# Order of the first transfers, the router's banks and the first expert's tokens in a two-layer trunk

### Which function is being tuned?

```python
cond = jax.nn.silu(c)
for layer in range(2):
    mod = (cond @ w_ada[layer] + b_ada[layer])[:, None, :]
    sh_m, sc_m, g_m, sh_f, sc_f, g_f = jnp.split(mod, 6, axis=-1)
    h = x * (1.0 + sc_m) + sh_m                  # x: 256 tokens x 1024
    proj = h @ w_in[layer]                       # then four groups of heads, two with a bias table
    ...
    x = _layernorm(ALPHA * x + (1.0 + g_m) * mix, ln_mix_g[layer], ln_mix_b[layer])
    h = x * (1.0 + sc_f) + sh_f
    f = _swiglu(h, ...) if layer == 0 else _moe(h, ...)
    x = _layernorm(ALPHA * x + (1.0 + g_f) * f, ln_ffn_g[layer], ln_ffn_b[layer])

def _moe(h, w_router, w_gate, w_up, w_down):     # 8 experts, 2 for each token
    logits = (t @ w_router).astype(F32)
    top_val, top_idx = lax.top_k(logits, TOP_K)
    combine = ...                                # softmax of the two, spread over the experts
    for e in range(N_EXPERTS):
        y = y + combine[:, e:e + 1] * _swiglu(t, w_gate[e], w_up[e], w_down[e])
```

### What was edited?

x is issued after four halves of chunks instead of eight, and the small parameters wait for the eighth half instead of the sixth. TensorE turns x after the second chunk, with matmuls on ones between the chunks; ScalarE writes hT of features 0 to 511 after the second chunk and, with VectorE, the rest after the fourth. The large constants are issued later, and TensorE waits for them later. The router's logits and the ranks go to two banks that are free at that time, and VectorE reads them there. For the first expert, the tokens' turning, rounding and rest are done by halves of the features, and the expert's first two weight halves wait for the first half only.

```diff
--- before.py
+++ after.py
@@ -245,8 +245,6 @@
         if l == 0:
             for a in FFN_ADA:
                 ada(*a)
-        else:
-            m(("router",), ("rank",))
     return u
 
 
@@ -475,6 +473,12 @@
         f_a_split = sem("f_a_split")
 
         iota_in = sem("iota_in")
+        router_full = sem("router_full")
+        rank_full = sem("rank_full")
+        rank_in = sem("rank_in")
+        high_first = sem("high_first")
+        low_first = sem("low_first")
+        last_turned = sem("last_turned")
         sel_mask = sem("sel_mask")
         spill_ready = sem("spill_ready")
         sel_ready = sem("sel_ready")
@@ -617,7 +621,7 @@
             sp.dma_start(cond[:], c_in[0].rearrange("(k p) -> p k", p=P),
                          allow_slow_non_contiguous=True).then_inc(cond_in, 16)
             for n, s in enumerate(stream):
-                if n == 2 * len(FIRST_ADA):
+                if n == 4:
                     sp.dma_start(x[:], x_in[0].rearrange("(t p) d -> p t d", p=P)).then_inc(x_landed, 16)
                 if n >= RING:
                     reuse(n)
@@ -661,7 +665,7 @@
 
                 return bass.AP(a.tensor, a.offset, [[0, P], [1, n]])
 
-            landed(pool, 2 * len(FIRST_ADA) - 3)
+            landed(pool, 2 * len(FIRST_ADA) - 1)
             for i, a in enumerate((diff_lam_q1, diff_lam_k1, diff_lam_q2, diff_lam_k2)):
                 load(lamr[:, :, i, :], bass.AP(a.tensor, a.offset, [[0, P], [32, L], [1, 32]]))
             load(sinkb[:], bass.AP(swa_sinks.tensor, swa_sinks.offset, [[0, P], [H, L], [1, H]]))
@@ -862,17 +866,22 @@
             act.dma_start(posi, bass.AP(positions.tensor, positions.offset, [[0, P], [1, T]])).then_inc(pos_in, 16)
             act.dma_start(posc[:], positions.rearrange("(t p) -> p t", p=P),
                           allow_slow_non_contiguous=True).then_inc(pos_in, 16)
+            def first_h(t, ks):
+                for k in ks:
+                    ins = A(hT[:, k, P * t:P * t + P], lg[:, 2 * t + k // 4, P * (k % 4):P * (k % 4) + P], ACT.Identity,
+                            bias=modc[:, 0, 0, 0, k:k + 1], scale=modc[:, 0, 0, 1, k:k + 1])
+                return ins
+
+            ada(0, FIRST_ADA[1])
+            act.wait_ge(misc_free, use_of[("ada", 0, FIRST_ADA[1])] + 1)
+            act.wait_ge(x_turned, 1)
+            for t in range(NT):
+                first_h(t, range(4))
             act.dma_start(cst[:, C_BLK:C_END], consts[:, C_BLK:C_END]).then_inc(rest_in, 16)
-            for c in FIRST_ADA[1:]:
+            for c in FIRST_ADA[2:]:
                 ada(0, c)
             act.wait_ge(misc_free, use_of[("ada", 0, FIRST_ADA[-1])] + 1)
-
-            act.wait_ge(x_turned, 1)
-            for t in range(NT):
-                for k in range(4):
-                    ins = A(hT[:, k, P * t:P * t + P], lg[:, 2 * t, P * k:P * k + P], ACT.Identity,
-                            bias=modc[:, 0, 0, 0, k:k + 1], scale=modc[:, 0, 0, 1, k:k + 1])
-            ins.then_inc(h0_ready, 1)
+            first_h(0, range(4, KC)).then_inc(h0_ready, 1)
 
             def high(i, h):
 
@@ -1043,10 +1052,9 @@
                         if h - F_SPLITS in ADA_PE_AT:
                             ada(*FFN_ADA[ADA_PE_AT[h - F_SPLITS]])
                 else:
-                    b = take(("router",))
-                    A(rt[:, :, 0, :], b[:, 0:NT * E].rearrange("p (t e) -> p t e", t=NT), ACT.Copy).then_inc(misc_free, 1)
-                    b = take(("rank",))
-                    A(rank[:], b[:, 0:(NT + 1) * E].rearrange("p (a e) -> p a e", e=E), ACT.Copy).then_inc(misc_free, 1)
+                    act.wait_ge(rank_full, 1)
+                    act.wait_ge(sel_ready, 1)
+                    A(rank[:], lg[:, 1, 0:(NT + 1) * E].rearrange("p (a e) -> p a e", e=E), ACT.Copy).then_inc(rank_in, 1)
 
                     act.wait_ge(dn_inv, L + 1)
                     A(rt[:, :, 1, :], rt[:, :, 1, :], ACT.Exp).then_inc(dn_rs, 1)
@@ -1064,9 +1072,29 @@
                         act.wait_ge(gat_done, i * 3 + 2)
                         A(h_hi[:], ye.rearrange("p (k s) -> p k s", k=KC), ACT.Copy).then_inc(gat_done, 1)
 
+                    def first_tokens():
+
+                        def turned(k):
+                            return A(ye[:, P * k:P * k + P], lg[:, 2 + k // 4, P * (k % 4):P * (k % 4) + P], ACT.Identity,
+                                     bias=lnm[:, 2, 0, k:k + 1], scale=lnm[:, 2, 1, k:k + 1])
+
+                        rounded = lambda u: A(h_hi[:, 4 * u:4 * u + 4, :],
+                                              ye[:, 512 * u:512 * u + 512].rearrange("p (k s) -> p k s", k=4), ACT.Copy)
+                        act.wait_ge(gat_full, 1)
+                        for k in range(4):
+                            ins = turned(k)
+                        ins.then_inc(gat_done, 1)
+                        act.wait_ge(gat_done, 1)
+                        rounded(0).then_inc(high_first, 1)
+                        act.wait_ge(last_turned, 1)
+                        rounded(1).then_inc(gat_done, 2)
+
                     def start(i, e):
                         for h in range(EARLY_SPLITS if isinstance(i, int) else 0, SPLITS):
                             high(i, h)
+                        if isinstance(i, int):
+                            first_tokens()
+                            return
                         tokens(i, 0)
                         tokens(i, 1)
                         tokens_high(i)
@@ -1230,10 +1258,9 @@
                 ada(0, c)
             dve.wait_ge(x_turned, 1)
             dve.wait_ge(misc_free, use_of[("ada", 0, FIRST_ADA[-1])] + 1)
-            for t in range(NT):
-                for k in range(4, KC):
-                    ins = V.tensor_scalar(hT[:, k, P * t:P * t + P], lg[:, 2 * t + 1, P * (k - 4):P * (k - 3)],
-                                          modc[:, 0, 0, 1, k:k + 1], modc[:, 0, 0, 0, k:k + 1], ALU.mult, ALU.add)
+            for k in range(4, KC):
+                ins = V.tensor_scalar(hT[:, k, P:2 * P], lg[:, 3, P * (k - 4):P * (k - 3)],
+                                      modc[:, 0, 0, 1, k:k + 1], modc[:, 0, 0, 0, k:k + 1], ALU.mult, ALU.add)
             ins.then_inc(h0_ready, 1)
             dve.wait_ge(pos_in, 32)
             dve.wait_ge(rest_in, 16)
@@ -1555,11 +1582,13 @@
                         ins = V.tensor_reduce(token_id[:, t:t + 1], cst[:, C_BEFORE + t * T:C_BEFORE + t * T + T], AX.X, ALU.add)
                     then(ins)
 
-                    dve.wait_ge(misc_free, use_of[("router",)] + 1)
-                    logit, less, top, gt, eq, cum, need = (rt[:, :, n, :] for n in range(7))
+                    dve.wait_ge(router_full, 1)
+                    scored = lambda n: lg[:, n, 0:NT * E].rearrange("p (t e) -> p t e", t=NT)
+                    logit = scored(0)
+                    _, less, top, gt, eq, cum, need = (rt[:, :, n, :] for n in range(7))
                     wide = [P, NT, E]
                     for t in range(NT):
-                        ins = V.max(rt[:, t, 2, :], rt[:, t, 0, :])
+                        ins = V.max(rt[:, t, 2, :], lg[:, 0, E * t:E * t + E])
                     then(ins)
                     V.tensor_tensor(gt, logit, top[:, :, 1:2].to_broadcast(wide), ALU.is_gt)
                     then(V.tensor_tensor(eq, logit, top[:, :, 1:2].to_broadcast(wide), ALU.is_equal))
@@ -1574,8 +1603,8 @@
                     V.tensor_tensor(less, logit, top[:, :, 0:1].to_broadcast(wide), ALU.subtract).then_inc(dn_inv, 1)
 
                     dve.wait_ge(sel_mask, 1)
-                    dve.wait_ge(misc_free, use_of[("rank",)] + 1)
-                    then(V.scalar_tensor_tensor(slots[:, 0], rank[:, 0:NT, :], -UNUSED, gt, ALU.add, ALU.mult))
+                    dve.wait_ge(rank_full, 1)
+                    then(V.scalar_tensor_tensor(slots[:, 0], scored(1), -UNUSED, gt, ALU.add, ALU.mult))
                     then(V.tensor_scalar(slots[:, 0], slots[:, 0], UNUSED, None, ALU.add))
 
                     def weights():
@@ -1591,6 +1620,7 @@
                     def second_tiles():
 
                         then(V.tensor_scalar(slots[:, 1], slots[:, 0], float(P), None, ALU.subtract))
+                        dve.wait_ge(rank_in, 1)
                         over, nth_over, hit, found = (spill[:, n, :] for n in range(4))
                         then(V.tensor_scalar(over, rank[0:1, NT, :], float(P), None, ALU.is_gt))
                         then(V.tensor_tensor_scan(nth_over, ones[0:1, 0:E], over, 0.0, ALU.mult, ALU.add))
@@ -1648,6 +1678,20 @@
                                                   ALU.is_equal, ALU.mult)
                         ins.then_inc(wsel_ready, 1)
 
+                    def first_tokens_low():
+                        rest = lambda u: V.tensor_tensor(
+                            h_lo[:, 4 * u:4 * u + 4, :], ye[:, 512 * u:512 * u + 512].rearrange("p (k s) -> p k s", k=4),
```

(57 more changed lines are left out.)

### What did one profiled run look like?

The page is one execution under the profiler, slowest core; times in us unless marked ns, Lnnn a source line. Parts: engine busy times, 40 slices in busy tenths (PEclk is TensorE's granted clock), DMA queues, the critical chain, the costliest instruction groups (busy, mean ns, idle before and its releaser), DMA issues.

```text
span 1411.7 us, 19055 instructions
## 1 busy us (share of the span) xinstructions
PE 1317.6 (93%) x6568; PEld 1060.6 (75%) x6569; DVE 1132.2 (80%) x1337; ACT 865.2 (61%) x1227; POOL 56.0 (4%) x81
## 2 busy tenths in 40 slices
PE   2899799999998988899999999999999999999995
PEld 1678548999876874477888888888888888888773
DVE  6488769888864757449989888998898998888996
ACT  1235634444442357356787877877878778778773
POOL 3300010000000000000000000000000000000100
PEclk9999899999999999989999999999999999999998
DMA  9984449998873540439999999999999999999960
GB/s 316 345 299 178 148 123 313 323 310 326 318 252 103 191 153 13 169 110 331 362 389 389 373 386 358 379 381 366 377 375 364 384 360 375 382 366 378 387 248 33
DMA packets 208255, 414.17 MB, mean 293 GB/s; under 512 B 8824, under 2 KB 68632, under 8 KB 208192
## 3 DMA queue, kind: packets, MB, share of 16 engines
q1 hardware_dynamic: 200848, 391.93, 77.7%
q0 software_dynamic: 6336, 20.26, 4.2%
q10 hardware_dynamic: 1008, 1.13, 0.2%
HBM read 407.52 MB, written 7.88 MB: 294 GB/s over the span
## 4 chain that ended last, share of the span: by engine, by line
PE 83%; DVE 8%; ACT 5%; DMA 2%; issue 1%; SPq 1%; DVEq 0%; ACTq 0%
PE lg L2071 10%; PE lg L2073 10%; PE lg L2072 10%; PE misc L1780 7%; PE misc L2072 6%; PE misc L2071 6%; PE misc L2073 6%; PE lg L1982 3%; PE lg L1852 3%; PE lg L1851 3%; PE lg L1853 3%; DVE w_lo L1298 3%; PE misc L1785 2%; PE misc L1824 2%; DMA x<-in_x 2%; PE lg L1867 1%
## 5 line engine op out<-in xcount | busy, mean ns | idle before, releaser
L1298 DVE TENSOR_TENSOR w_lo<-ring,w_hi 128x1024 fp32r<-128x1024 f32 x528 | 616.5, 1219 | 64.6 <-ACT w_hi L881 64.4
L881 ACT ACTIVATE w_hi<-ring 128x1024 fp32r<-128x1024 f32 x528 | 526.5, 1060 | 30.8 <-PE lg L2073 17.9
L2071 PE MATMUL lg<-w_hi,h_hi 128*128 128x512 f32 (+1 forms) x768 | 292.7, 381 | 4.6 <-DVE w_lo L1298 4.6
L2073 PE MATMUL lg<-w_hi,h_lo 128*128 128x512 f32 (+1 forms) x768 | 288.3, 375 | 0.0
L2072 PE MATMUL lg<-w_lo,h_hi 128*128 128x512 f32 (+1 forms) x768 | 287.6, 375 | 0.0
L2071 PEld LDWEIGHTS lg<-w_hi,h_hi 128*128 128x128 f32 x768 | 145.0, 189 | 33.5 <-DVE w_lo L1298 4.6
L2073 PEld LDWEIGHTS lg<-w_hi,h_lo 128*128 128x128 f32 x768 | 144.7, 188 | 28.3
L2072 PEld LDWEIGHTS lg<-w_lo,h_hi 128*128 128x128 f32 x768 | 144.7, 188 | 26.3 <-issue 0.2
L2071 PE MATMUL misc<-w_hi,a_hi 128*128 128x512 f32 x352 | 141.6, 402 | 0.0
L2072 PE MATMUL misc<-w_lo,a_hi 128*128 128x512 f32 x352 | 139.5, 396 | 0.0
L2073 PE MATMUL misc<-w_hi,a_lo 128*128 128x512 f32 x352 | 138.6, 394 | 0.0
(11 more groups left out here) (351 smaller groups left out, 1661.6 us busy)
## 6 DMA issues: line engine op xcount, KB each, us to landing
ring<-in_moe_w_gate SPq DMA_DIRECT2D x88, 1024.0 KB, 6.3
ring<-in_moe_w_up SPq DMA_DIRECT2D x88, 1024.0 KB, 6.3
ring<-in_moe_w_down SPq DMA_DIRECT2D x88, 1024.0 KB, 5.5
ring<-in_w_ada SPq DMA_DIRECT2D x48, 1024.0 KB, 8.0
ring<-in_w_in SPq DMA_DIRECT2D x16, 1024.0 KB, 9.3
ring<-in_ffn_w_gate SPq DMA_DIRECT2D x11, 1024.0 KB, 6.6
ring<-in_ffn_w_up SPq DMA_DIRECT2D x11, 1024.0 KB, 6.8
ring<-in_ffn_w_down SPq DMA_DIRECT2D x11, 1024.0 KB, 5.8
```

Of the source, the lines that this page charges most:

```text
L881: A(w_hi[:, h % SPLITS, :], half_slot(ring, h), ACT.Copy).then_inc(hi_ready, 1)
L1298: V.tensor_tensor(half_slot(w_lo, h), half_slot(ring, h), w_hi[:, h % SPLITS, :].bitcast(F32), ALU.subtract).then_inc(lo_ready, 1)
L2071: mm(out_, hi, wh[:, c0:c0 + n], start=first, stop=False)
L2073: ins = mm(out_, lo, wh[:, c0:c0 + n], start=False, stop=last)
```

### How long did it take before?

| what | value |
|---|---|
| time, median of 3 runs | 1418.31 us (1415.93 to 1419.7) |
| profiled execution, its own time | 1413.75 us, span 1411.7 us |
| busy: TensorE, VectorE, ScalarE | 93%, 80%, 61% of the span |
| granted TensorE clock, 45 to 63 us | 0.84 |
| granted TensorE clock, 602 to 609 and 609 to 615 us | 0.50 and 0.58 |
| VectorE adds the mask to the bias rows from | 86.28 us |
| TensorE's wait for w_lo in 619 to 720 us | 1.9 us, once |
| chain that ended last, by engine | PE 83%, DVE 8%, ACT 5%, DMA 2% |

### What was expected?

The prediction took the start as waiting for bytes, then a chain, and the experts as bound by TensorE, so gains reach the end: 7 - 2 + 4.5 = 9.5 us. It predicted 1408.5 us, range 1402 to 1415.

### What happened to the run time?

The kernel now needs 1.4% less time.

The kernel takes 1398.26 us after the change (1397.39 to 1398.92), against 1417.59 us before (1415.93 to 1419.7): a ratio of 0.9862, 95% interval 0.9845 to 0.9880.

A forecast was written before the change was run, and what follows sets the result against it.

The forecast's parts named there:

- The projection starts 4 us sooner: Kernel start: with x sent four transfers earlier, the first projection starts near 41 us instead of 45.04, 4 us sooner.
- the landing of the last modulation chunk's second half: Kernel start: the last chunk, now the last to come with the parameters behind it, was put at about 33.5 us.
- The clock is worth 3 us there: First projection: added matmuls on ones keep the clock, so its 64 matmuls, 17.40 us at clock 0.84, gain 3 us.
- The bias rows cost 2 us: Attention stage: bias rows land near 83 us, VectorE wants them at about 79; about 4 us lost, 2 us charged.
- The rival: Late bias rows stall attention by 10 us and the expert starts at half clock: about 1423 us; slower given 0.03.
- The router and the first expert bring 4.5 us: Router to first expert: slots about 1.7 us earlier, expert about 4 us earlier still, counted as 4.5 us in all.
- The halves: First expert: waiting for four turned tiles and half of h_hi and h_lo only, it starts about 4 us earlier still.
- The slots: Router: two copies and one keep-warm leave before the ranks, so the slots, at 608.11 us, come about 1.7 us earlier.
- a slow clock in the expert: First expert: the gather's clock of 0.58 may last into it; router and expert gains counted as 4.5 us in all.
- Both gains reach the end: Experts: they are bound by TensorE, so the start's and the router's gains both reach the end, 9.5 us in all.

### Why was the prediction wrong?

The direction was right. Two gains were sized too small, one by a landing that was put too late and one by a wait that was left out, and two costs that were charged never came. The forecast was 9.5 us of gain, made of 4 us at the first projection's start, 3 us of clock in it, 2 us lost to late bias rows, and 4.5 us at the router and first expert. (Taken from 1418.31 us that is 1408.8; the forecast says 1408.5.) Measured were 19.3 us.

The main cause is the order of work at the start. Before, x landed last of what hT needs, at 36.5 us, and 16 transposes (3.7 us), the last modulation product, the scales and all of hT stood behind it. With x sent four transfers earlier, the transposes and half of hT are done while VectorE still sums the last chunks. The start's edits alone, on the old kernel, brought 11.8 us (1419.2 to 1407.42); the end's edits alone, those of the router and the first expert, 7.9 us (to 1411.35). The start's 11.8 us hold the matmuls on ones as well (2.9 us by the medians when they alone are taken out, 1.9 by the trace) and the bytes issued later (1.2 us). No run moves x alone; without any matmuls on ones the scores of the first head group still come 7.4 of the 9.3 us sooner.

- **The projection starts 4 us sooner.** It started 6.4 us sooner (45.04 to 38.67). The step that failed is the landing of the last modulation chunk's second half, which the forecast put at 33.5 us: it landed at 30 us. VectorE's sums are then the limit, by a little: VectorE asks for that half at 30.60 us and finds it there. Part of this the last five matmuls on ones take back, which the forecast's sum left out: they hold the projection from 37.22 us, when hT is ready, to 38.67. In the test the constants and the small parameters were issued ahead again (in the first 29.6 us their two queues moved 1.24 MB before the change and 0.41 after): only 1.4 us at the projection and 1.2 us in the whole were lost. The Trainium skill, "DMA: Bandwidth & Descriptors", section "Queues, rings and completion order", says that each DMA engine takes turns between the queues that have work for it. The trace agrees in so far as with those bytes on the other queues the sixth half chunk is summed from 26.09 us instead of 24.57; it does not show the turns themselves. The forecast also took three quarters of hT as written early; it is half, 8 of 16 tiles, and ScalarE and VectorE write four each of the rest in 1.5 us, so the sum does not suffer by it.
- **The clock is worth 3 us there.** Right: the projection's 64 matmuls took 14.44 us instead of 17.39. With the matmuls on ones taken out they took 16.82, at a granted clock of 0.66 in the first 7 us, behind 0.50 while TensorE mostly waited. The Trainium skill, "TensorE: Matmul & The Clock Gate", section "Part 1: The HAM clock gate (the "warmup" mystery)", says that the throttled state is the default and activity releases it. These rows agree; one does not fit as plainly, since with the start's edits alone the clock was 0.50 over 595 to 602 us, while TensorE's records of the router's products and of matmuls on ones fill that stretch.
- **The bias rows cost 2 us.** They cost nothing that the end shows. They were about 4 us earlier than forecast (VectorE went on at 79.09 us, not 83), as GpSimd's issues begin when the last chunk lands, and that came at 30 us: the same step that failed above. VectorE waited 2.14 us and was 0.6 us late for the scores, and TensorE's lead of 9.3 us was the same 30 us later. The rival, a stall of 10 us in attention with an expert at half clock, did not come: the clock was 1.00 from the expert's start.
- **The router and the first expert bring 4.5 us.** From the turning of the last tokens to the expert's first product the traces show 24.45 us before and 17.16 after: 7.3 us. The halves were sized well (4 us forecast; 3.9 us from the slots to the expert). Two things were not. The slots, VectorE's step behind the ranks, came 3.4 us sooner, not 1.7, since the forecast put one wait at nothing: the alternating bank held the router's matmuls back until ScalarE had read hT out of it. With the old banks put back the kernel took 1402.09 us, 3.8 us more. Of that wait 1.3 us show as such (2.25 to 0.93 us from turning to first router matmul); the rest are the copies, one set of matmuls on ones, and the clock of the router, part of which is luck: in this one trace the router's matmuls took 3.72 us, in four others with the new banks 4.8 to 5.0. And some 1.2 us were taken off for a slow clock in the expert, which did not occur.
- **Both gains reach the end.** By the medians yes: 0.9923 x 0.9942 = 0.9865 for the parts, 0.9862 for the whole. Between the traces before and after, 9.3 us at the scores had shrunk to 6.0 by the second layer's turning.

One step was missing altogether: that the clock falls in other places in each trace. The two traces account for 14.9 us: 9.3 at the scores (5 forecast: 7 less the 2 for the bias rows), 3.3 of it lost again by the second layer's turning, 7.3 at the router and expert, 1.6 within the experts. The loss is clock in part: in attention the granted clock was 0.59 over 130 to 150 us after the change, 0.66 over 140 to 155 us before; as the dense part began it was 0.76 over 213 to 220 us, before 1.00 over 220 to 227. The gain in the experts is clock as well: VectorE keeps TensorE waiting once in the first expert in both kernels (1.9 us, until 650.47, and 1.7 us, until 636.89), but only before did the clock fall behind it, as the windows of before and of after show (columns: the stretch and its length, busy time of TensorE, its weight loads, VectorE, ScalarE and GpSimd, granted clock, DMA share, GB/s):

```profile
645.00:650.00 5.00, 3.62 (x16) 2.62 (x14) 4.45 (x24) 2.46 (x4) 0.00 (x0) 1.00 1.01 374
650.00:655.00 5.00, 4.53 (x14) 3.50 (x15) 5.00 (x6) 1.79 (x2) 0.00 (x0) 0.66 0.72 237
```

```profile
635.00:640.00 5.00, 3.30 (x16) 2.57 (x16) 5.00 (x5) 2.50 (x3) 0.00 (x0) 1.00 1.02 361
640.00:645.00 5.00, 5.00 (x25) 4.13 (x23) 5.00 (x6) 4.62 (x6) 0.00 (x0) 1.00 0.81 224
```

Of the eight traced kernels, two show this fall, the two with both the old banks and the whole tokens; with only one of these put back the clock stayed at 1.00 behind the wait.

The remaining 4.4 us lie in executions that have no trace. In those measured beside the experiments, the kernel before took 1414.5 to 1416.5 us at a mean granted clock of 0.981 and 1415.4 to 1421.7 at 0.972 to 0.976, and the latter were the more frequent. After the change all were at 0.979 to 0.982. At like clock some 15 to 17 us are the change's own, by an estimate from 14.9 us between the two traces (both at 0.979) and 16.7 between the executions before at 0.981 and those after. The other 2 to 4 would be half-clock stretches that it happens to avoid. Where these lie before was not seen, and with four executions after the change it stays open whether it avoids them always.

By the medians the halves (6.6) and banks (3.8) taken out singly come to 10.4 us, more than the 7.9 that the end brings alone. The traces come nearer: from the turning to the expert it takes 18.1 to 18.4 us in the three other traces with both edits, 22.5 without the halves and 22.2 without the new banks, which makes 7.8 to 8.4 us for the two. What the other 2 us are is not settled; the clocks differ (0.974 to 0.979 without the halves), and so do the series in which the kernels ran.

### What carries over to other kernels?

When a tensor is the last transfer to land, ask first what stands behind it: sending it earlier takes that work out of the chain (with the matmuls on ones, and with the other bytes still ahead, the projection started 5 us sooner by it, 40.09 instead of 45.04), while taking 0.8 MB from ahead of the last chunk gave 1.4 us more there and 1.2 us in the whole, as the next limit (VectorE's sums) was close behind. A shared rotating bank is a wait too, and it shows as a matmul released by an engine that reads something else. A forecast of a one per cent effect needs more than one execution of the kernel before: here one trace was 4 us below the median.

### What was not expected of the hardware?

The kernel's time mostly goes with its mean granted clock from one execution to the next, on a single core: 1414.54 us at 0.981 and 1421.74 us at 0.973 for the same program (but 1415.37 at 0.975). The half-clock stretches also move between programs that are alike in the stretch itself: behind the first expert's wait for the rest of a weight half (w_lo) the clock fell before the change and not after it. The matmuls on ones cost something where the clock is down: with the bytes put ahead again, the set of eight took 5.91 us instead of 3.70 and held the last modulation product until 36.79 us, 1.6 us after VectorE had finished its sum (34.48 + 0.75). The bytes are not the reason: in two traces with the start just as after the change, those without the halves and without the new banks, the set took 5.4 and 5.6 us.
